# The first modulation of a two-mixer backbone layer in two halves of its channels, with column-group sums and the own tokens as an input

**Profile.** How to read it: one execution, slowest core, us unless ns; L and a number is a source line. 1 busy time by engine, 2 the same in 40 slices (tenths; PEclk the granted TensorE clock), 3 DMA queues, 4 the chain that set the end, 5 groups by cost and what they waited for, 6 DMA issues and landing times.

```text
span 580.8 us, 10633 instructions; the slowest of 8 cores (575.6 to 580.8 us)
## 1 busy us (share of the span) xinstructions
PE 514.9 (89%) x3462; PEld 422.8 (73%) x3462; DVE 356.3 (61%) x960; ACT 251.6 (43%) x483; POOL 72.8 (13%) x124
## 2 busy tenths in 40 slices
PE   1396499999998997889997898989899999999994
PEld 1242388788787877768885787779899999966662
DVE  1478698977968742704677485687544333566554
ACT  2243872572857449244344323373212212455542
POOL 0000100000000000141414020031003334300003
PEclk9879599999999999989999899999999999999998
DMA  8999411133432435552422320164997777778701
GB/s 239 317 251 339 148 43 68 58 96 127 139 108 75 150 115 146 178 185 75 153 60 79 110 73 2 72 227 122 299 340 234 241 243 236 243 247 264 237 1 45
DMA packets 29764, 92.69 MB, mean 160 GB/s; under 512 B 4368, under 2 KB 6800, under 8 KB 29584
## 3 DMA queue, kind: packets, MB, share of 16 engines
q1 hardware_dynamic: 27984, 88.11, 47.5%
q10 hardware_dynamic: 1728, 3.92, 2.2%
HBM read 90.44 MB, written 1.57 MB: 158 GB/s over the span
## 4 chain that ended last, share of the span: by engine, by line
PE 66%; DVE 11%; DMA 9%; ACT 6%; issue 5%; SPq 2%; POOL 1%; DVEq 1%; ACTq 0%; POOLq 0%
PE bank L183 12%; PE bank L778 12%; PE bank L184 11%; PE bank L185 11%; DMA ada_rest<-in_w 4%; DMA x_lat_raw<-in_x_lat 3%; PE bank L806 3%; PE bank L523 3%; PE bank L465 3%; PE bank L744 2%; PE bank L536 2%; DMA w_raw<-in_w 2%; PE bank L580 1%; SPq L395 1%; PE bank L558 1%
## 5 line engine op out<-in xcount | busy, mean ns | idle before, releaser
L778 PE MATMUL bank<-h,w_late 128*128 128x162 f32 x512 | 70.9, 300 | 0.0
L778 PEld LDWEIGHTS bank<-h,w_late 128*128 128x128 f32 x512 | 70.7, 189 | 0.0
L183 PE MATMUL bank<-h_lat_hi,w_lo 128*128 128x512 f32 x160 | 65.5, 409 | 0.6 <-DVE h_lat_lo L1407 0.6
L185 PE MATMUL bank<-h_lat_hi,w_hi 128*128 128x512 f32 x160 | 63.9, 399 | 0.0
L184 PE MATMUL bank<-h_lat_lo,w_hi 128*128 128x512 f32 x160 | 63.4, 396 | 0.0
L1795 DVE TENSOR_TENSOR w_lo<-w_late,w_hi 128x1024 fp32r<-128x1024 f32 x32 | 39.1, 1225 | 27.4 <-ACT w_hi L1186 27.4
L1186 ACT ACTIVATE w_hi<-w_late 128x1024 fp32r<-128x1024 f32 x32 | 33.8, 1060 | 25.7 <-PE bank L185 25.7
L1438 DVE SCALAR_TENSOR_TENSOR xc<-lx_padded,vecs_sb,xc 128x128 f32<-128x128 f32 (+2 forms) x160 | 43.5, 348 | 1.7
L1220 POOL TENSOR_TENSOR w_lo<-w_raw,w_hi 128x1024 fp32r<-128x1024 f32 x8 | 19.1, 2385 | 202.4 <-ACT w_hi L866 202.2
L523 PE MATMUL bank<-h_own,w_raw 128*128 128x160 f32 x256 | 38.0, 302 | 6.5 <-ACT Q L955 2.7
L447 PE MATMUL bank<-squares,ones 128*128 128x512 f32 (+1 forms) x48 | 23.7, 665 | 22.1 <-ACT squares L840 22.1
(11 more groups left out here) (230 smaller groups left out, 1134.1 us busy)
## 6 DMA issues: line engine op xcount, KB each, us to landing
w_late<-in_w SPq DMA_DIRECT2D x72, 512.0 KB, 4.8
w_raw<-in_w SPq DMA_DIRECT2D x64, 512.0 KB, 4.1
ada_first<-in_w SPq DMA_DIRECT2D x5, 1024.0 KB, 14.6
x_lat_raw<-in_x_lat SPq DMA_DIRECT2D x2, 2048.0 KB, 20.1
ada_rest<-in_w SPq DMA_DIRECT2D x3, 1024.0 KB, 22.7
lru_w_sb<-in_lru_w ACTq DMA_DIRECT2D x4, 640.0 KB, 4.1
x_ctx_raw<-in_x_ctx SPq DMA_DIRECT2D x1, 1184.0 KB, 8.2
pos_cols_sb<-in_pos_cols SPq DMA_DIRECT2D x1, 640.0 KB, 11.2
```

The costliest lines, as they stand in the source:

```text
L183: nc.tensor.matmul(out, w_lo, x_hi, start=start, stop=False)
L185: return nc.tensor.matmul(out, w_hi, x_hi, start=False, stop=stop)
L778: ins = mm(g.bank[bk.bank(("ff1", m))][:, 0:OWN + 2], g.late[:, n % LATE_RING, k * P:(k + 1) * P], g.h2[:, k, :], start=k == 0, stop=k == ...
```

**Starting point.**

| what | before |
|---|---|
| time, median of 3 runs | 581.74 us (581.74 to 585.27) |
| profiled execution: span of the slowest core | 580.8 us (cores 575.6 to 580.8) |
| busy PE / PEld / DVE / ACT / POOL | 514.9 / 422.8 / 356.3 / 251.6 / 72.8 us |
| chain that ended last, by engine | PE 66%, DVE 11%, DMA 9%, ACT 6%, issue 5% |
| HBM read / written | 90.44 / 1.57 MB |

**Computes.**

```python
def rms_norm(x, gain):
    y = xf * lax.rsqrt(jnp.mean(xf * xf, axis=-1, keepdims=True) + EPS)
    return y * gain
def run_trunk(x, cond, p, ...):          # once for 256 context, once for 1024 latent tokens, D_MODEL = 1024
    m = silu(cond) @ w_ada + b_ada       # 1024 x 6144
    sh1, sc1, g1, sh2, sc2, g2 = split(m, 6)
    h = rms_norm(x, norm1_gain) * (1.0 + sc1) + sh1
    hq, hf, hi, hgate, lx, lg = split(h @ w_in, ...)      # mixer
    ...                                  # HGRN2 scan; centred convolution of lx, then RG-LRU scan
    x = x + g1 * (mix @ w_out)
    h = rms_norm(x, norm2_gain) * (1.0 + sc2) + sh2
    x = x + g2 * (square(relu(h @ w_ff1)) @ w_ff2)
    return rms_norm(x, final_gain)
xs = x_sample + grid_pos_embed(...)      # latent tokens alone
```

**Modification.** The scale and shift columns of `w_ada` are laid out by halves of the channels (`w_mod`, two chunks of 4 MB, each in two transfers). The first chunk's transfers follow the tokens; the second chunk's follow the first two `w_raw` tiles. Channels 0 to 511 are modulated and split first; the `lx` units of t = 0 and 1 run their products for those four k, keep six PSUM banks open, and finish with the other four k. The second chunk's products with the condition stand behind the fourth of those half units, its transposition behind the fifth. Sums of squares are taken in four column groups of 32 (a quarter of the tokens in each), root and reciprocal act on a quarter of the columns, and a product with `spread` brings the result back to all partitions in PSUM, from which x is normalised. Third piece: its normalisation stands within the first chunk's work. The own tokens are read again as an input, with their positions added by GpSimd; the store to `x_scratch` is gone. `lx(2, 2)` stands ahead of `gates(0)`.

```diff
...
-ADA_ORDER = [("ada", 8 + k) for k in range(8)] + [("ada", k) for k in range(8)]
+CHUNKS = 2
+CK = KT // CHUNKS
+MOD_COLS, MOD_BLOCKS = 2 * CK * P, CK // 2
+ADA_FIRST = [("first", KT * chunk + k) for chunk in range(CHUNKS) for k in range(KT)]
...
-LX01 = ((0, 0), (0, 1), (1, 0), (2, 0), (1, 1), (2, 1))
+LX01 = ((0, 0), (0, 1), (1, 0), (1, 1), (2, 0), (2, 1))
...
+        uses = [(("sum", p), 4 + p) for p in range(3)] + [(("spread", p), p) for p in range(3)]
+        uses += [(("lx", t, p), (0, 1, 2, 4, 5, 6)[i]) for i, (p, t) in enumerate(LX01)]
+        uses += [(u, (0, 1, 2)[i % 3]) for i, u in enumerate(main_units())] + [(("out", OUT_EARLY - 1), 7)]
...
-    for i in range(8):
-        to, at = (g.ada_first[0], 2 * i) if i < 5 else (g.ada_first[1], 2 * i - 10)
-        if i == 1:
-
-            sp.wait_ge(g.pos_added, 6)
-            sp.dma_start(a["x_scratch"][:, :, 0:NL], g.x["L"][:, :, SLOTS * NL:HALF_L]).then_inc(g.x_stored, 16)
-            sp.dma_start(a["x_scratch"][:, :, NL:OWN], g.x["C"][:, :, SLOTS * NC:HALF_C]).then_inc(g.x_stored, 16)
-        sp.dma_start(to[:, at:at + 2, :], a["w"][2 * i:2 * i + 2].rearrange("k p n -> p k n")).then_inc(g.ada_in[i], 16)
+
+    def mod_weights(chunk):
+        for i, ks in enumerate((slice(0, HALF_K), slice(HALF_K, KT))):
+            if chunk:
+                bk.wait_full(sp, ("sum", i + 1))
+            sp.dma_start(g.mod_w[chunk][:, ks, :], a["w_mod"][chunk][:, ks, :]).then_inc(g.mod_in[chunk][i], 16)
+    mod_weights(0)
...
+        sp.dma_start(g.raw[:, n % RAW, :], a["w"][n]).then_inc(g.raw_in[n % RAW], 16)
+        if n == 1:
+            for chunk in range(1, CHUNKS):
+                mod_weights(chunk)
         if tile == ("gate", 3):

             bk.wait_full(sp, ("f", HEADS - 1, 4))
-            sp.wait_ge(g.x_stored, 32)
-            sp.dma_start(g.x_own[:, :, :], a["x_scratch"]).then_inc(g.x_own_in, 16)
+            sp.dma_start(g.x_own[:, :, :], a["x_own"]).then_inc(g.x_own_in, 16)
+            sp.dma_start(g.pos_own[:, :, :], a["pos_own"]).then_inc(g.x_own_in, 16)
...
     def sums(p):

-        n = PIECES[p][2]
+        w = PIECES[p][2] // GROUPS
+        bank = g.bank[bk.bank(("sum", p))]
         bk.wait_free(pe, ("sum", p))
-        pe.wait_ge(g.squared, p + 1)
         for k in range(KT):
-            ins = mm(g.bank[bk.bank(("sum", p))][:, 0:n], g.ones[:, :], g.squares[p % 2][:, k, 0:n], start=k == 0, stop=k == KT - 1)
+            if k in (0, HALF_K):
+                pe.wait_ge(g.squared, SQUARED[p][k // HALF_K])
+            for j in range(GROUPS):
+                ins = mm(bank[32 * j:32 * j + 32, 0:w], g.ones[:, 0:32], g.squares[(p + 1) % 2][:, k, j * w:(j + 1) * w],
+                         start=k == 0, stop=k == KT - 1)
         bk.filled(ins, ("sum", p))

+    def spread(p):
+
+        w = PIECES[p][2] // GROUPS
+        bk.wait_free(pe, ("spread", p))
+        pe.wait_ge(g.inverted, p + 1)
+        for j in range(GROUPS):
+            ins = mm(g.bank[bk.bank(("spread", p))][:, j * w:(j + 1) * w], g.spread[:, j, :], g.rstd[:, p, 0:w], start=True, stop=True)
+        bk.filled(ins, ("spread", p))
...
+        if first:
+            if k % HALF_K == 0:
+                pe.wait_ge(g.mod_in[order][k // HALF_K], 16)
+            weights, cond, w = g.mod_w[order][:, k, :], g.cond_wide, MOD_COLS // 4
         else:
+            tile = ("ada", 8 * part + k)
             g.wait_raw(pe, tile)
-            weights = g.raw_tile(tile)
+            weights, cond, w = g.raw_tile(tile), g.cond_s, 2 * P
         for j in range(4):
-            ins = mm(bank[32 * j:32 * j + 2, 0:2 * P], g.cond_s[:, k, :], weights[:, 2 * P * j:2 * P * (j + 1)],
+            ins = mm(bank[32 * j:32 * j + cond.shape[-1], 0:w], cond[:, k, :], weights[:, w * j:w * (j + 1)],
                      start=k == 0, stop=k == KT - 1)
         ins.then_inc(g.ada_used, 1)
...
+    def lx_chunk(chunk, p, t):
+
+        name, (r, c0, n) = ("lx", t, p), PIECES[p]
+        s = PLACE["lx", t][0]
+        pe.wait_ge(g.lo_ready, SPLITS.index(("lx", t)) + 1)
+        if chunk == 0:
+            bk.wait_free(pe, name)
+        for k in range(CK * chunk, CK * (chunk + 1)):
+            if k % 2 == 0:
+                pe.wait_ge(g.lo_made, CK // 2 * (3 * chunk + p) + k % CK // 2 + 1)
+            cols = slice(k * P, (k + 1) * P)
+            ins = exact_product(nc, g.bank[bk.bank(name)][:, 0:n], g.w_hi[:, s, cols], g.w_lo[:, s, cols],
+                                g.h_hi[r][:, k, c0:c0 + n], g.h_lo[r][:, k, c0:c0 + n], k == 0, k == KT - 1)
+        if chunk == CHUNKS - 1:
+            bk.filled(ins, name)
...
-    pe.wait_ge(g.setup, 3)
-    for p in range(3):
-        sums(p)
-    pe.wait_ge(g.cond_ready, 1)
-    for part in (1, 0):
-        for k in range(KT):
-            ada(part, k)
-    turn(1)
-    turn(0)
-    for p, t in LX01:
-        lx(t, p)
+    pe.wait_ge(g.setup, 5)
+    sums(0)
+    spread(0)
+    sums(1)
+    spread(1)
+    pe.wait_ge(g.cond_ready, 3)
+    for k in range(KT):
+        ada(ADA_PARTS[0], k)
+    sums(2)
+    turn(ADA_PARTS[0])
+    spread(2)
+    for chunk in range(CHUNKS):
+        for i, (p, t) in enumerate(LX01 if chunk < CHUNKS - 1 else sorted(LX01, key=lambda unit: unit[1])):
+            lx_chunk(chunk, p, t)
+            if chunk < CHUNKS - 1:
+                if i == 3:
+                    for k in range(KT):
+                        ada(ADA_PARTS[chunk + 1], k)
+                if i == 4:
+                    turn(ADA_PARTS[chunk + 1])
     lx(2, 0)
     lx(2, 1)
+    lx(2, 2)
     gates(0)
-    lx(2, 2)
     for half in range(2):
...
+    def place_own():
+
+        pool.wait_ge(g.x_own_in, 32)
+        grid = lambda ks: g.x_own[:, ks, 0:NL].rearrange("p f (r c) -> p f r c", c=GRID_W)
+        shape = [P, 4, NL // GRID_W, GRID_W]
+        row = g.pos_own[:, :, 0:2].unsqueeze(3).broadcast_to(shape)
+        col = g.pos_own[:, :, 2:2 + GRID_W].unsqueeze(2).broadcast_to(shape)
+        for ks, position in ((slice(0, HALF_K), row), (slice(HALF_K, KT), col)):
+            g.nc.gpsimd.tensor_tensor(grid(ks), grid(ks), position, ALU.add).then_inc(g.x_own_placed, 1)
...
+    def invert_root(p):
+        w = PIECES[p][2] // GROUPS
+        bk.wait_read(dve, ("sum", p))
+        vec.reciprocal(g.rstd[:, p, 0:w], g.rstd[:, p, 0:w]).then_inc(g.inverted, 1)
+
     def normalize(p):
         r, c0, n = PIECES[p]
-        at = (0, LC, LC + HALF_L)[p]
-        bk.wait_read(dve, ("sum", p))
-        vec.reciprocal(g.rstd[:, at:at + n], g.rstd[:, at:at + n]).then_inc(g.inverted, 1)
-        dve.wait_ge(g.inverted, p + 1)
-        dve.wait_ge(g.x_stored, 32)
+        name = ("spread", p)
+        bk.wait_full(dve, name)
         x = g.x[r][:, :, c0:c0 + n]
-        tt(x, x, g.rstd[:, at:at + n].unsqueeze(1).broadcast_to([P, KT, n]), ALU.mult).then_inc(g.normed, 1)
+        bk.read(tt(x, x, g.bank[bk.bank(name)][:, 0:n].unsqueeze(1).broadcast_to([P, KT, n]), ALU.mult), name)
...
+        for k in range(k0, k0 + CK // 2):
             t = g.x[r][:, k, at:at + size]
             ins = do(t, t, ACT.Identity, scale=g.amp1[:, k, c:c + 1], bias=g.m_(k, c))
         ins.then_inc(g.affine, 1)
-        act.wait_ge(g.affine, p + 1)
+        act.wait_ge(g.affine, done)
         if p == 0:
-            act.wait_ge(g.halo_scaled, 2)
-        for half in (slice(0, KT // 2), slice(KT // 2, KT)):
-            if half.start:
-                act.wait_ge(g.affine2, p + 1)
-            do(g.h_hi[r][:, half, c0:c0 + n], g.x[r][:, half, c0:c0 + n], ACT.Copy).then_inc(g.hi_made, 1)
+            act.wait_ge(g.halo_scaled, 2 * chunk + 2)
+        for k in range(k0, k0 + CK, 2):
+            if k + 2 > k0 + CK // 2:
+                act.wait_ge(g.affine2, done)
+            do(g.h_hi[r][:, k:k + 2, c0:c0 + n], g.x[r][:, k:k + 2, c0:c0 + n], ACT.Copy).then_inc(g.hi_made, 1)
...
+    add_positions(0)
     small_constants()
-    for p in range(3):
-        normalize(p)
-    modulation(1)
-    modulation(0)
-    modulate(0)
+    invert_root(0)
+    add_positions(1)
+    normalize(0)
+    add_positions(2)
+    invert_root(1)
+    normalize(1)
+    first_modulation(0)
+    modulate(0, 0)
     lo(0)
-    low_half(0)
-    modulate(1)
+    invert_root(2)
+    low_parts(0, 0)
     lo(1)
-    modulate(2)
-    low_half(1)
-    low_half(2)
+    modulate(0, 1)
+    low_parts(0, 1)
+    normalize(2)
+    modulate(0, 2)
+    low_parts(0, 2)
+    for chunk in range(1, CHUNKS):
+        first_modulation(chunk)
+        modulate(chunk, 0)
+        modulate(chunk, 1)
+        low_parts(chunk, 0)
+        modulate(chunk, 2)
+        low_parts(chunk, 1)
+        low_parts(chunk, 2)
     lo(2)
...
+    both = w_ada[:2 * KT].reshape(2, KT, P, CHUNKS, CK * P)
+    w_mod = np.stack([both[1], both[0]], 0).transpose(3, 2, 1, 0, 4).reshape(CHUNKS, P, KT, MOD_COLS)
...
```

More of the change, by code:

```diff
@@ L66 @@
 SPLITS = [t for t in STREAM if IS_SPLIT(t)]
-ADA_TILES = ADA_ORDER + [t for t in STREAM if t[0] == "ada"]
-ADA_PARTS = (1, 0, 2, 3, 4, 5)
```

(193 more changed lines are left out.)

59 lines of the change are left out of this document (33 added, 26 removed).

**Outcome.** The edit saved 0.56% of the run time.

| what | before | after |
|---|---|---|
| time, median of 20 runs each | 583.15 us | 580.06 us |
| ratio, 95% interval | | 0.9944 (0.9923 to 0.9966) |
| profiled execution: span of the slowest core | 580.8 us | 579.4 us |
| busy PE / DVE / ACT / POOL | 514.9 / 356.3 / 251.6 / 72.8 us | 507.3 / 351.3 / 244.4 / 75.2 us |
| HBM written | 1.57 MB | 0.92 MB |

A forecast was written before the change was run, and what follows sets the result against it. Transfers were taken to bound the kernel up to the first lx product, then TensorE. The 23 us gained there, less 5 of TensorE idle and 2 at the gates, left 16: 581.7 - 16 = 565.7 us, range 560 to 573.

The forecast's parts named there:

- the sum's term of 5 us for what the split gives back on TensorE: Third piece's normalisation and the second half's modulation, behind a transposition, together idle TensorE 5 us, leaving 18 of 23 us.
- The first lx product near 45 us, 23 us earlier: First half's weights land near 38 us; the first lx product starts some 7 us later, 23 us earlier than before.
- The sums out of the way by column groups, a quarter of the time: Two latent sums on TensorE, 16.93 us before, shrink to a quarter if column groups overlap as in the condition's products.
- VectorE's modulation ends some 10 us earlier: Ahead of the first gates, VectorE gains less than TensorE: its modulation ends only some 10 us earlier.
- The convolutions hold the gates for 2 us beyond TensorE: At the first gates, convolutions may hold the gates for 2 us, cutting the gain from 18 to 16 us.
- Own tokens as an input, 7 us: In the transfers ahead of the first lx product, dropping the store and the held issue saves some 7 us.
- The rival, VectorE setting the pace with waits up to 584 us: VectorE paces both halves, convolutions and weight splits; all 23 us and more lost in waits: 584 us; no separate chance given.

The follow-up runs named there:

- the second series: Changed kernel with both the new bank order and the second half's products moved earlier; 588.47 us against 601.78 for the kernel before, ratio 0.9784.

**Why the prediction was wrong.**

The forecast was 565.7 us, 16 us below the time before; measured were 580.06 against 583.15, a ratio of 0.9944. The step that failed is the sum's term of 5 us for what the split gives back on TensorE: the six units ended 5.5 us earlier instead of 18. The main cause is the place of the second half's modulation: by core medians it began at 73.5 us, where the undivided one had begun at 62.5. Half the work took 11.7 us up to the last split part instead of 21.9, so the halving saved 10.2 us and the later start took 11.0 back; the last split part came at 85.2 us instead of 84.4, and VectorE's convolutions, the gates and the q products behind it hardly moved. Two runs show this, each by moving that start. With nothing changed but the PSUM banks of the six units it began at 66.4 us and the kernel took 572.27 us. With nothing changed but the order of the second half's products (behind the second half unit instead of the fourth, with its rows ahead of the third piece on ScalarE) it began at 63.5 us and the kernel took 568.8 us.

Point by point:

- **The first lx product near 45 us, 23 us earlier.** Nearly: 49.5 by core medians, 19.2 earlier. The products that need the last of the first half's weights started at 39.1 us by core medians, where I had the weights landing near 38; the first lx product came 10.4 us behind them, where I had allowed 7. These products took 1.9 us and the third piece's sums 2.0 more, and only then were the rows turned. The third piece's `spread` product, ahead of the first lx product in TensorE's order, held that one up to 1.2 us beyond the end of its last input.
- **The sums out of the way by column groups, a quarter of the time.** This held. On the slowest core the two latent pieces' sums took 1.93 + 1.93 + 3.14 = 7.0 us instead of 16.93, but at unlike granted clocks. At a granted clock of 1.00 in both kernels one latent piece's sums took 2.0 us (the third piece's, by core medians) instead of 7.0: 3.6 times less, and 4 times less counted from product to product (0.107 us for each four in column groups, 0.43 us for each full product). The Trainium skill, "TensorEngine Tiling (Array Packing)", section "Theoretical Speedup", gives up to 4 times for a dimension of at most 32; the trace agrees, with these 3.6 times.
- **5 us of TensorE idle between the first lx product and the end of these units, which leaves 18.** This is the step that failed. By core medians the stretch grew from 31.3 to 44.8 us, by 13.5 and not by 5. The idle time in it rose from 0.2 to 7.6 us; the second half's products and transposition, which I had not counted among these units, took 4.0 us; and TensorE's products ran 7.1 us of the stretch at 1.2 GHz instead of 4.7.
- **VectorE's modulation ends some 10 us earlier.** It failed with that step: it ended 0.8 us later. I had counted the transposition behind the fifth half unit, but not what stands ahead of it on TensorE: the products, behind four half units, the third of which waited for a bank.
- **The convolutions hold the gates for 2 us beyond TensorE.** This was too little. With the second half's products moved earlier, the last split part came 9.3 us ahead of where the kernel before had it, about the 10 us that I had forecast, and the first gates came 10.2 us earlier: they went with VectorE's chain, and not with the forecast of 18 us less 2. That this kernel, at 568.8 us, still took 15 us less than the kernel before, near the forecast gain of 16, is in part luck, as some 5 us of it came only behind the gates.
- **The bank was not seen.** The first latent unit took PSUM bank 2, into which the third piece's `spread` product had gone, and so waited 4.56 us for a normalisation that it doesn't need. The Trainium skill, "PSUM — Partial Sum Buffer", section "PSUM bank collisions raise a hardware error", asks for semaphores by bank and quadrant, not by address; here the two uses overlap in their addresses too, so this case shows what such a guard cost, these 4.56 us, and not that it has to go by bank. With the units' banks reordered alone the wait was gone and the kernel took 572.27 us, 7.8 us less: the wait had also cost clock, 7.6 us at 1.2 GHz between the first lx product and the first gates against 2.6 without it.
- **Own tokens as an input, 7 us.** Put alone into the kernel before, this brought the first lx product 3.8 us forward and gave a ratio of 0.9942, the whole change's measured gain. So the term was about half of what I had counted, and that the first half's weights came nearly when forecast is in part luck: the products that need them started 18.9 us earlier, of which I had put 12 down to waiting for 4 MB instead of 8. What made up the rest no run isolated.
- **The rival, VectorE setting the pace with waits up to 584 us,** was nearer to what happened: with one lx unit put back behind the gates, TensorE waited 4.5 us for the convolution, and the time, 581.21 us, stayed within 1.2 us of the changed kernel's.

What stays open: of the 4.3 us by which the changed kernel's core medians ended earlier in the profiled executions, 1.4 were there at the first q product. Another 3.4 us came between the first q product and the first product with the late weights (`w_late`), a stretch of 181.7 instead of 185.1 us, in which the changed kernel's execution also spent 1.7 us instead of 6.8 at 1.2 GHz; 0.8 us were lost behind. With the second half's products moved earlier that stretch took 182.8 us with 6.8 us at 1.2 GHz, so about 2 us of it are not the clock; TensorE's idle time in it was 14.9 us instead of 16.5, but no run isolated why. Which share of the 11.3 us that this order gained is due to TensorE and which to the order on ScalarE was not tried either.

**What to carry to other kernels.**

When work is halved so that the first half can start early, compute when the second half starts: half of the work saves only what its start doesn't give back, 10.2 against 11.0 us here. Walk each in-order engine's queue up to the small producers of the second half (its products, its row copy, its transposition) and put them where that engine would wait anyway; here 3.66 us of products filled most of a wait of 4.56 us. And after any change of PSUM assignment, look for waits whose releaser is not an input of the instruction.

**What the runs showed of the hardware.**

An idle stretch of TensorE cost more than its length. Without the wait for the shared bank (4.4 us by core medians, 4.56 on the slowest core) the stretch from the first lx product to the first gates took 52.0 us instead of 58.7. TensorE's products had run 7.1 us of it at 1.2 GHz with the wait and 2.6 without. A latent lx product followed the one before it after 0.43 us at 1.2 GHz and after 0.23 us at 2.4 GHz, so 4.5 us less at the lower clock save 2.1 us by my estimate; with the 4.4 us that makes 6.5 of the 6.7 us.

The level of the clock differs between series of runs, too: the kernel before took 583.75 us in one and 601.78 us in another, its cores' median granted clock 0.97 and 0.92. The one profile from the second series has stretches at a granted clock of 0.81, 148 us of a core's time in the mean; in the others only 1.2 and 2.4 GHz appear.

Products of 128x32 weights in four column groups overlapped: four of them, on 128 columns each, followed the four before after 0.107 us, one product of 128x128 weights on 512 columns the one before after 0.43 us, both at 2.4 GHz.
